# First weight tile of a joint input product taken from the un-normed stream, the norm's factor multiplied onto that tile's result

## The diff under test

ScalarE, after squaring chunks 2g and 2g+1 of the residual stream, also writes them times both gains to a new buffer `scaled_x`. TensorE takes group 0 of `in2` from `scaled_x` and writes it to banks 0 and 1: chunks 0 to 5 in the place of the first 9 `busy_pe` products, then the norm's sums (now in bank 2), then chunks 6 and 7 in the place of the other 2, then the rows of the root. VectorE writes `h` as before for the other groups, but keeps a copy of the root after chunk 2 and multiplies the result of group 0 by it after chunk 5, which also takes the place of ScalarE's emptying of that group. Groups 1 to 14 follow; group 1 (one output chunk) now waits for `h` chunk by chunk, and the bias table's products stand behind group 2. The product of the two gains is made earlier, and the normed `x` signals once at its end.

```diff
@@ -177,7 +177,7 @@
             out = m.pairs[:, at % 2, c, 0:T] if chunks == 2 else \
                 m.pairs[:, at % 2, c // 2, (c % 2) * T:(c % 2) * T + T]
             for k in range(min(kt, k_end - j * kt)):
-                if arrival and g == 0 and c == 0:
+                if arrival and c == 0:
                     arrival(k)
                 last = pe.matmul(out, w[:, k, c, :], rhs(j * kt + k),
                                  start=(j == 0 and k == 0), stop=(j * kt + k == k_end - 1))
...
@@ -488,6 +488,8 @@
 
 NORM_ACT = 5
 TWO_NORMS = 5
+TWO_NORMS_BANK = 2
+FIRST_PARTS = 6
 
 
 def normed_arrival(s, by_act):
...
@@ -507,7 +509,7 @@
     ins.then_inc(sem["squares"], s.one("squares"))
 
 
-def residual_squares_act(s, m, name, t0, t1, places, earlier=None, seven=False):
+def residual_squares_act(s, m, name, t0, t1, places, earlier=None, seven=False, scaled=None):
 
     act, sem = s.eng, s.sem
     for g in range(DK // 2):
...
@@ -519,6 +521,10 @@
         square_act(s, m, 2 * g, t0, t1, places)
         act.wait_ge(sem["dve_emptied"], EMPTIED_BEFORE[name] + g + 1)
         square_act(s, m, 2 * g + 1, t0, t1, places)
+        for k in (2 * g, 2 * g + 1):
+            if scaled:
+                act.activation(scaled[:, k, :], m.x[:, k, t0:t1], ACT.Copy, scale=m.both_gains[:, k:k + 1]) \
+                    .then_inc(sem["h_ready"], s.one("h_ready"))
 
 
 def residual_pe(s, m, name, rhs, T, k_end=None, seven=None):
...
@@ -530,23 +536,23 @@
             product_group_pe(s, m, name, g, rhs, T, k_end=k_end)
 
 
-def norm_sums_pe(s, m, total):
+def norm_sums_pe(s, m, total, at=0):
 
 
     pe, sem = s.eng, s.sem
     pe.wait_ge(sem["sq_total"], s.next("sq_total"))
     for j in range(total.shape[-1] // P):
-        ins = pe.matmul(m.bank[:, 0, j:j + 1], total[:, j * P:j * P + P], m.const("ones")[:, 0:1], start=True, stop=True)
+        ins = pe.matmul(m.bank[:, at, j:j + 1], total[:, j * P:j * P + P], m.const("ones")[:, 0:1], start=True, stop=True)
     ins.then_inc(sem["mean_sq"], s.one("mean_sq"))
 
 
-def norm_rows_pe(s, m, T):
+def norm_rows_pe(s, m, T, at=0):
 
 
     pe, sem = s.eng, s.sem
     pe.wait_ge(sem["root_out"], s.next("root_out"))
     for j in range(T // P):
-        ins = pe.matmul(m.bank[:, 0, j * P:j * P + P], m.col_root[:, j:j + 1].broadcast_to([P, P]), m.const("ident"),
+        ins = pe.matmul(m.bank[:, at, j * P:j * P + P], m.col_root[:, j:j + 1].broadcast_to([P, P]), m.const("ident"),
                         start=True, stop=True)
     ins.then_inc(sem["root_rows"], s.one("root_rows"))
 
...
@@ -634,32 +640,38 @@
     act.wait_ge(sem["mean_sq"], s.next("mean_sq"))
     act.wait_ge(sem["scaled"], s.next("scaled"))
     act.activation(m.col_root[:, 0:2], m.col_root[:, 0:2], ACT.Sqrt, bias=m.eps(1), scale=1.0 / D)
-    act.activation(m.col_root[:, 2:4], m.bank[:, 0, 2:4], ACT.Sqrt, bias=m.eps(0), scale=1.0 / D) \
+    act.activation(m.col_root[:, 2:4], m.bank[:, TWO_NORMS_BANK, 2:4], ACT.Sqrt, bias=m.eps(0), scale=1.0 / D) \
         .then_inc(sem["root"], s.one("root"))
 
 
 def two_norms_dve(s, m):
 
     dve, sem = s.eng, s.sem
-    dve.tensor_tensor(m.both_gains, m.vec("norm_f"), m.vec("norm_mix"), ALU.mult) \
+    sums = m.bank[:, TWO_NORMS_BANK, :]
+    dve.wait_ge(sem["mean_sq"], s.next("mean_sq", TWO_NORMS))
+    dve.tensor_scalar(m.col_root[:, 0:2], sums[:, 2:4], 1e-6, None, ALU.mult) \
         .then_inc(sem["dve_step"], s.one("dve_step"))
     dve.wait_ge(sem["dve_step"], s.made("dve_step"))
-    dve.wait_ge(sem["mean_sq"], s.next("mean_sq", TWO_NORMS))
-    dve.tensor_scalar(m.col_root[:, 0:2], m.bank[:, 0, 2:4], 1e-6, None, ALU.mult) \
-        .then_inc(sem["dve_step"], s.one("dve_step"))
-    dve.wait_ge(sem["dve_step"], s.made("dve_step"))
-    dve.tensor_tensor(m.col_root[:, 0:2], m.col_root[:, 0:2], m.bank[:, 0, 0:2], ALU.add) \
+    dve.tensor_tensor(m.col_root[:, 0:2], m.col_root[:, 0:2], sums[:, 0:2], ALU.add) \
         .then_inc(sem["scaled"], s.one("scaled"))
     norm_root_dve(s, m, TOK)
     for k in range(DK):
-        dve.scalar_tensor_tensor(m.h[:, k, CTX:TOK], m.x[:, k, CTX:TOK], m.both_gains[:, k:k + 1], m.bank[:, 0, 0:SEQ],
+        dve.scalar_tensor_tensor(m.h[:, k, CTX:TOK], m.x[:, k, CTX:TOK], m.both_gains[:, k:k + 1], sums[:, 0:SEQ],
                                  ALU.mult, ALU.mult).then_inc(sem["h_rest"], s.one("h_rest"))
+        if k == 2:
+            dve.tensor_copy(m.first_root, sums[:, 0:SEQ]).then_inc(sem["dve_step"], s.one("dve_step"))
+        if k == 5:
+            wait_product(s, "in2", 0)
+            dve.wait_ge(sem["dve_step"], s.made("dve_step"))
+            dve.tensor_tensor(m.c2[:, IN2_FIRST[0]:IN2_FIRST[0] + 2, :], m.bank[:, 0:2, 0:SEQ],
+                              m.first_root[:, None, :].broadcast_to([P, 2, SEQ]), ALU.mult) \
+                .then_inc(sem["act_emptied"], 1)
     dve.wait_ge(sem["h_rest"], s.made("h_rest"))
     for k in range(DK):
         ins = dve.scalar_tensor_tensor(m.x[:, k, CTX:TOK], m.x[:, k, CTX:TOK], m.vec("norm_f")[:, k:k + 1],
-                                       m.bank[:, 0, SEQ:TOK], ALU.mult, ALU.mult)
-        ins.then_inc(sem["dve_step"], s.one("dve_step"))
-    dve.wait_ge(sem["dve_step"], s.made("dve_step"))
+                                       sums[:, SEQ:TOK], ALU.mult, ALU.mult)
+    ins.then_inc(sem["h_rest"], s.one("h_rest"))
+    dve.wait_ge(sem["h_rest"], s.made("h_rest"))
 
 
 def ada_parts(m, li, w, segs):
...
@@ -749,10 +761,8 @@
             seven_group_pe(s, m, down, g, lambda j: (halves(m.big_hidden(T), 8 * j, 4), m.hidden_terms[j]),
                            before=arrived)
         pe.wait_ge(sem["first_out"], FIRST_OUT_AT["mlp1_down", 3])
-        busy_pe(s, m, m.bank[:, 1, :], 9)
-        norm_sums_pe(s, m, m.h[:, 0, :])
-        busy_pe(s, m, m.bank[:, 1, :], 2)
-        norm_rows_pe(s, m, TOK)
+        in2_first_pe(s, m)
+        norm_rows_pe(s, m, TOK, TWO_NORMS_BANK)
         return
 
     def conditions(n, last):
...
@@ -828,6 +838,10 @@
             ada_dve(s, m, 1, (0, 4), [(0, "norm1_1", 1)])
         if li == 1 and g == 0:
             ada_dve(s, m, 1, (11, 12), [])
+            dve = s.eng
+            dve.tensor_tensor(m.both_gains, m.vec("norm_f"), m.vec("norm_mix"), ALU.mult) \
+                .then_inc(s.sem["dve_step"], s.one("dve_step"))
+            dve.wait_ge(s.sem["dve_step"], s.made("dve_step"))
 
     if li == 0:
         mlp0_up_dve(s, m)
...
@@ -2276,6 +2290,24 @@
     return [c for c in range(IN2_FIRST[g], IN2_FIRST[g] + 2) if c < 12 or 19 <= c < 26]
 
 
+def in2_first_pe(s, m):
+
+
+    pe, sem = s.eng, s.sem
+    tile = TILE_AT["in2", 0, 0]
+    w = m.ring[:, tile % RING, :].rearrange("p (k c n) -> p k c n", k=8, n=P)
+    pe.wait_ge(sem[f"tile_in{tile % RING}"], (tile // RING + 1) * 16)
+    for part in (range(FIRST_PARTS), range(FIRST_PARTS, DK)):
+        for c in range(2):
+            for k in part:
+                if c == 0:
+                    pe.wait_ge(sem["h_ready"], s.next("h_ready"))
+                ins = pe.matmul(m.bank[:, c, 0:SEQ], w[:, k, c, :], m.scaled_x[:, k, :], start=(k == 0), stop=(k == DK - 1))
+        if part[0] == 0:
+            norm_sums_pe(s, m, m.h[:, 0, :], TWO_NORMS_BANK)
+    ins.then_inc(sem["tiles_used"], 1)
+
+
 def in2_group_pe(s, m, g, arrival):
 
     name, at = in2_at(g)
...
@@ -2316,8 +2348,10 @@
             pe.wait_ge(sem["zl_ready"], s.next("zl_ready"))
             for w, name in enumerate(("cmp_k", "cmp_v")):
                 product_pe(s, m, name, lambda k: m.zl[:, w, k, :], 2 * N_CMP)
-        in2_group_pe(s, m, g, None if g else arrival)
-        if g == 0:
+        if g:
+            in2_group_pe(s, m, g, arrival if g == 1 else None)
+        if g == 2:
+            pe.wait_ge(sem["h_rest"], s.next("h_rest"))
             pe.wait_ge(sem["p2_consts"], 16 * 6)
             for w in range(2):
                 ins = pe.matmul(m.bank[0:16, 2 + w, :], m.rel_tab, m.one_hot[:, w, :], start=True, stop=True)
...
@@ -2381,11 +2415,14 @@
                 wait_product(s, cmp, 0)
                 act.activation(m.cmp_hid[:, w], m.pairs[:, GROUP_AT[cmp, 0] % 2, :, 0:2 * N_CMP],
                                ACT.Gelu_apprx_tanh).then_inc(sem["act_emptied"], s.one("act_emptied"))
+        if g == 0:
+            s.one("act_emptied")
+            continue
         wait_product(s, name, at)
         k, n = IN2_FIRST[g], 1 if g == 1 else 2
         act.activation(m.c2[:, k:k + n, :], m.pairs[:, GROUP_AT[name, at] % 2, 0:n, 0:SEQ], ACT.Copy) \
             .then_inc(sem["act_emptied"], s.one("act_emptied"))
-        if g == 0:
+        if g == 2:
             act.wait_ge(sem["table_done"], s.next("table_done"))
             for w in range(2):
                 ins = act.activation(m.h[0:16, 2 * w:2 * w + 2, 0:256],
...
@@ -2994,6 +3031,8 @@
         self.hidden_terms = [four_terms(big, 8192 + 2048 * j) for j in range(4)]
         self.ffn_terms = [four_terms(big, 6144 + 2048 * j) for j in range(3)]
```

(4 more changed lines are left out.)

## The computation

```python
def rmsnorm(x, g, eps=NORM_EPS):
    xf = x.astype(jnp.float32)
    y = xf * lax.rsqrt(jnp.mean(xf * xf, axis=-1, keepdims=True) + eps)
    return (y * g.astype(jnp.float32)).astype(x.dtype)
...
def first_block(x, c, ctx, c_ctx, ada_w, ada_b, norm1_g, norm2_g, mlp_w1, mlp_w2, hy_w_in, hy_w_out,
...
        xl = xl + mod_l[5] * sq_relu_mlp(hl, mlp_w1[li], mlp_w2[li])
...
    return rmsnorm(xl, norm_f_g)
...
def rms_norm(x, g):
    xf = x.astype(jnp.float32)
    return (xf * lax.rsqrt(jnp.mean(xf * xf, axis=-1, keepdims=True) + RMS_EPS)).astype(x.dtype) * g
...
def second_block(x, rel_bias, norm_mix, norm_ffn, w_in, forget_bias, qk_gain, cmp_pos, cmp_w1, cmp_w2,
...
        h = rms_norm(x, norm_mix[l])
        cols = split_columns(h @ w_in[l])
```

## Where the time went without the edit

| what | value |
|---|---|
| time, median of 3 runs | 2241.14 us |
| profiled execution, its own time | 2248.06 us |
| span of its trace | 2246.3 us |
| TensorE matmul busy | 2196.9 us, 98% of the span |
| VectorE / ScalarE / GpSimd busy | 1181.3 / 515.2 / 159.0 us |
| TensorE's share of the chain that ended last | 35% of the span, VectorE 1% |
| granted clock 1640 to 1645 / 1645 to 1650 / 1650 to 1655 / 1655 to 1660 us | 1.00 / 0.86 / 0.50 / 0.96 |
| last of the four squares of the last chunks on ScalarE | starts at 1644.53, 0.40 us |

### Profiler output for the unedited kernel

How to read it: one execution, slowest core, us unless ns; L and a number is a source line. 1 busy time by engine, 2 the same in 40 slices (tenths; PEclk the granted TensorE clock), 3 DMA queues, 4 the chain that set the end, 5 groups by cost and what they waited for, 6 DMA issues and landing times. The chain is left out here.

```text
span 2246.3 us, 40031 instructions
## 1 busy us (share of the span) xinstructions
PE 2196.9 (98%) x17594; PEld 1748.7 (78%) x17594; DVE 1181.3 (53%) x2226; ACT 515.2 (23%) x1087; POOL 159.0 (7%) x180
## 2 busy tenths in 40 slices
PE   8999899999999999999999999999999999999999
PEld 5444699994688888885666667899988877789999
DVE  2464654444645655755555644487534253228884
ACT  3233732221100000014434433100011143302200
POOL 0003032220000000001211211000000000000000
PEclk9999999999999999999999999999999799999999
DMA  7222022221322245332212211545453422234443
GB/s 313 71 75 75 20 79 79 79 78 38 113 78 91 96 190 204 132 142 83 75 61 73 93 57 60 204 170 178 169 188 131 143 83 95 75 132 151 169 169 132
DMA packets 38246, 260.68 MB, mean 116 GB/s; under 512 B 4647, under 2 KB 6327, under 8 KB 7480
## 3 DMA queue, kind: packets, MB, share of 16 engines
q1 hardware_dynamic: 34416, 248.83, 30.6%
q10 hardware_dynamic: 2760, 6.11, 0.7%
q0 software_dynamic: 896, 3.18, 0.4%
HBM read 256.49 MB, written 1.08 MB: 115 GB/s over the span
## 5 line engine op out<-in xcount | busy, mean ns | idle before, releaser
L182 PE MATMUL pairs<-h_sb,ring_sb 128*128 128x512 f32 (+1 forms) x976 | 329.3, 499 | 1.6 <-ACT h_sb L568 0.9
L182 PEld LDWEIGHTS pairs<-h_sb,ring_sb 128*128 128x128 f32 x976 | 187.9, 194 | 141.0 <-issue 123.7
L1771 PE MATMUL pairs<-h_sb,ring_sb 128*128 128x512 f32 (+1 forms) x784 | 265.1, 494 | 0.0
L1771 PEld LDWEIGHTS pairs<-h_sb,ring_sb 128*128 128x128 f32 x784 | 147.8, 191 | 106.6 <-issue 95.5
L306 PE MATMUL pairs<-mid 128*128 128x128 f32 (+1 forms) x1232 | 182.2, 303 | 0.6 <-DVE mid L348 0.6
L306 PEld LDWEIGHTS pairs<-mid 128*128 128x128 f32 x1232 | 166.7, 193 | 9.4 <-issue 1.2
L326 DVE TENSOR_TENSOR mid<-ring_sb 128x512 f32<-128x512 f32 (+1 forms) x98 | 66.9, 682 | 119.3 <-DMA ring_sb<-weights 65.0
L182 PE MATMUL pairs<-big,ring_sb 128*128 128x256 f32 (+1 forms) x576 | 123.7, 381 | 3.4 <-DVE one L2843 2.8
L182 PEld LDWEIGHTS pairs<-big,ring_sb 128*128 128x128 f32 x576 | 110.8, 217 | 16.5 <-DVE one L2843 3.2
L306 PE MATMUL pairs<-h_sb,ring_sb 128*128 128x128 f32 (+1 forms) x736 | 107.4, 298 | 3.0 <-ACT h_sb L568 2.3
L2060 DVE SCALAR_TENSOR_TENSOR big<-pairs,vec_table,big 128x508 f32<-128x508 f32 (+3 forms) x128 | 76.9, 674 | 62.1 <-ACT big L1961 62.0
(11 more groups left out here) (504 smaller groups left out, 3541.2 us busy)
## 6 DMA issues: line engine op xcount, KB each, us to landing
ring_sb<-weights SPq DMA_DIRECT2D x237, 1024.0 KB, 4.8
x_sb<-tokens ACTq DMA_DIRECT2D x1, 2048.0 KB, 11.8
mid<-bias_table POOLq DMA_DIRECT2D x1, 1536.0 KB, 6.9
const_table<-consts ACTq DMA_DIRECT2D x1, 1200.0 KB, 10.1
mid<-bias_table POOLq DMA_DIRECT2D x1, 1024.0 KB, 11.7
out<-x_sb ACTq DMA_DIRECT2D x4, 256.0 KB, 2.5
lora_w<-lora ACTq DMA_DIRECT2D x1, 512.0 KB, 13.4
vec_table<-vectors SPq DMA_DIRECT2D x1, 285.0 KB, 16.3
```

Source lines behind the costliest of these rows:

```text
L182: last = pe.matmul(out, w[:, k, c, :], rhs(j * kt + k), start=(j == 0 and k == 0), stop=(j * kt + k == k_end - 1))
L1771: ins = pe.matmul(m.pairs[:, at % 2, c, 0:T], w[:, k, c, :], m.h[:, k, TOK - T:TOK], start=(k == 0), stop=(k == 7))
```

## On the chip

New time over old: 0.9966, so close to no change.

The changed kernel takes 2232.7 us (median of 9 runs, 2228.94 to 2237.14) against 2240.78 us before (median of 9, 2236.54 to 2247.29). The ratio is 0.9966, with a 95% interval of 0.9955 to 0.9977. By the ratio that is 7.6 us less (5.2 to 10.1), close to the 7.4 us that 2233.7 us had forecast; the two medians lie 8.1 us apart.

A forecast was written before the change was run, and what follows sets the result against it. TensorE, busy for 98% of the span, was taken to bound the kernel. Group 1 and the table would end at 1657.9 instead of 1665.5, a gain of 7.6 us; forecast 2233.7 us, 2231.0 to 2237.2 in 8 of 10 cases.

The forecast's parts named there:

- The path: Whole kernel: TensorE, busy for 98% of the span, bounds it, so what leaves its queue at the blocks' turn reaches the end.
- the rival by which the clock alone brings the gain: Longer filler in the kernel before: denser work keeps the clock up, stretch 50 to 53 us, 6 us or more faster; no chance given.
- The clock: TensorE, almost without a gap until 1651: stays near full; half clock in group 1 and part of group 2 loses about 2.5 us.
- the rows of the root 1.1 us later: Norm's chain on TensorE: behind the new instructions at 0.225 us each, the rows of the root end at 1651.0, 1.1 us later.
- the sum of 7.6 us: Turn of the blocks: group 1, with the table's 1.89 us counted in both, gives 1665.5 against 1657.9, a 7.6 us gain.
- two other terms: VectorE's inserted operations, 0.75 and about 0.4 us, and group 1's end at about 1656.0, after chunk 7 at about 1655.5.
- The two operations between the chunks of h: VectorE, among the eight h chunks: multiplying 512 columns takes 0.75 us and the copy about 0.4, before chunk 7.
- The way to the other side: Groups 1 and 2 wholly at half clock, group 1 waiting on VectorE: 7.6 us lost, 2241.5 us; no own chance, slower 0.02.

## Looking back

### Why the prediction was right, and which of its terms were off

**Main cause.** The gain comes from work that left TensorE's path. TensorE has to wait there for the chain of the norm, and ran products that nobody reads (the filler). The change puts the 32 instructions of the first group of the joint product (group 0) into this wait. From the start of the last products ahead to the end of the seventh group (group 6), the kernel took 61.64 us before and 52.90 us after, 8.74 us less. With the filler alone made as long as the new work, and the group left in its old place, it took 59.18 us, at the full clock like the changed kernel. So 6.28 us of the 8.74 come from the move itself (59.18 - 52.90), and 2.46 us from the clock that stays full when TensorE has more work there (61.64 - 59.18). The size of the move fits: group 0 takes 7.14 us at the full clock, and VectorE's two new operations cost 0.94 us of it again, which leaves 6.20 by this estimate. The smaller reorderings of the change did not shorten the norm's chain: group 1 starts 12.20 us into the stretch, and with the longer filler group 0 did so too.

**The path.** The prediction said that TensorE, busy for 98% of the span, sets the end, so that what leaves its queue here is won. For the change as a whole that was right: the kernel became 7.6 us faster (5.2 to 10.1), and the interval holds the 8.74 us of the stretch. For the clock's 2.46 us alone it is not shown: with only the filler lengthened, the kernel's times were 1.0007 (0.9993 to 1.0021) and 0.9996 (0.9984 to 1.0009) of before, where 2.46 us would be 0.9989. Both intervals exclude the change's 0.9966, so the rival by which the clock alone brings the gain is out. The interval of 7.6 us holds the move's 6.28 as well as the 8.74, so the split is shown in the traces' stretch and not in the times.

**The clock.** The prediction expected it to stay full, since TensorE works almost without a gap. It did: 1.00 in each stretch from 1640 to 1660 us, where the kernel before had 0.50 from 1650 to 1655. With 24 of the 32 instructions left out and TensorE idle for 4.79 us, the clock fell to 0.50, the sums over channels took 1.84 us instead of 0.95, and the stretch became 2.17 us longer though it held less work. The Trainium skill, in "TensorE: Matmul & The Clock Gate", section "What's actually happening", says that "the default state is throttled, and activity releases the throttle". These traces agree: 0.50 behind the idle time, and 1.00 where the work went on almost without a gap. A later product over which the clock was low although TensorE counts as busy stands in the last section.

**The step that was mis-sized: the rows of the root 1.1 us later.** The sum had the norm's chain delayed by 1.1 us: TensorE's new instructions, priced at 0.225 us each, would hold back the sums and then the rows of the root (the 8 instructions that spread it over all partitions), and the rows would take 1.74 us as before. Measured from the start of the last products ahead, group 1 of the changed kernel started after 12.20 us, and group 0 of the kernel before after 12.27 us: the chain was not delayed at all. The sums did start 0.31 us later (0.55 forecast) and the rows 0.61 us later (1.07 forecast). But the rows took 1.05 us and not 1.74, which gives the 0.61 back. Before, a part of them ran at a low clock; the stretch from the sums to the first instruction of group 0 had 0.79 in the mean:

```profile
1645.86:1650.58 4.72, 3.76 (x20) 3.04 (x21) 1.14 (x6) 0.45 (x2) 0.00 (x0) 0.79 0.00 0
```

The row was carried into the new sum at its old price, though the same text expected the full clock. Without this delay of 1.1 us the sum of 7.6 us would have been 8.7, and the stretch gave 8.74. That so small a remainder is left is in part luck, as two other terms were off by 0.2 and 0.3 us in opposite directions (below).

**The two operations between the chunks of h.** The prediction took 1.15 us for them. From start to start they cost 0.94 us (0.34 and 0.60), as their durations of 0.42 and 0.69 us overlap their neighbours. Done twice, they made the stretch 0.93 us longer, so they are on the path. As forecast, group 1 went with the chunks of `h` as they came, where group 1 of the kernel before ran behind complete data. TensorE waited 0.21 us for chunk 6, and for chunk 7 no more. The group ended 0.8 us after chunk 7 was there, and 0.5 was forecast.

**The way to the other side** was a low clock over groups 1 and 2 that takes everything back. The trace of the changed kernel did not show it. Even with TensorE idle for 4.79 us ahead, the loss was 2.17 us.

**What the totals can't show.** The profiled executions differ by 11.0 us in their spans (2246.3 and 2235.3), more than the change is worth. Of that, 8.74 us are in the stretch and 3.30 us in a later product of 30 columns with the group behind it (34.31 and 31.01 us), while the changed kernel entered the stretch 1.10 us later. A second trace of the kernel before had 32.64 us at that later place, the changed kernel with VectorE's two operations doubled 32.67, and the kernel before with the longer filler 31.03. The values do not go with the change, so the 3.30 us are taken for chance.

### What to carry to other kernels

Where an engine runs filler while it waits for a norm, look for real work of the next stage that is linear in the normed data: the per-token factor can be put on its result, and the chain hides it. Price an instruction at the clock that it will meet, not at the one it was measured at: here the same eight instructions took 1.74 and 1.05 us. Look at a gain of less than half a per cent on a stretch between two landmarks that hold the same work; it repeated to 0.01 us here, while whole executions of one kernel spread by 12 us and more. Then ask whether the times bear it out: they did for the change (8.74 us in the stretch, 7.6 in the times), and did not for the longer filler (2.46 us in the stretch, none seen in 22 executions).

### What the runs showed of the hardware that was not expected

The granted clock was low over a long product in which TensorE counts as busy throughout. The 128 instructions of the product of 30 columns follow each other without a gap, and in the kernel before the clock was 0.56 over them and 0.70 over the group of 256 columns behind (the last column but two):

```profile
1741.17:1765.61 24.44, 24.44 (x130) 24.44 (x128) 5.58 (x11) 2.19 (x3) 0.00 (x0) 0.56 0.50 172
1765.61:1775.48 9.87, 9.87 (x33) 8.21 (x34) 0.00 (x0) 0.22 (x1) 0.00 (x0) 0.70 0.30 106
```

The clock was low there in all seven traces, 0.56 to 0.63 over the 30 columns; what lowers it was not tested. How far it reaches over the group behind differs from run to run. In two traces of the same kernel that group had 0.70 and 0.83. The two together took 31.0 us in four traces, 32.6 to 32.7 in two and 34.31 in one. The Trainium skill, in "TensorE: Matmul & The Clock Gate", section "What's actually happening", calls the number of slow matmuls at the start of one kernel "run-variable"; these traces agree for a place far behind the start. The start of the compared stretch moved as well, from 1633.3 to 1643.6 us over the seven traces, with the work ahead of it nearly the same. Between two traces of the same kernel it moved by 5.33 us, and by 5.34 us between the two with the longer filler. What moves it stays open.
